# A mixer with its preparation spread over finer slots, and its inputs loaded during an earlier projection

## What was changed

The tiles of the mixer's constants, of its low-rank inputs and of the first group's inputs are now made by a class of their own, ahead of the projections. Their 16 loads (about 3 MB) stand at the head of the projection's load list, ahead of its first weights, and the small VectorE work on them at its tile 4. Two of the 16 r tiles are projected first, then all of k and v, then the other r tiles; before tile 10 the load list takes the first group's k, v, r, low-rank weights and state. In the mixer the preparation steps are given one by one to slots after each batch (20 slots, PREP_AT names ten), not after both batches. The products with brkr alternate between the two chunks of a stack (the two halves of the partitions), and they report in two parts. The first step of the next group's inverse moves from inside the chain to behind the outputs.

```diff
-def project(nc, io, name, dram, tiles, x_hi, x_lo, late=None):
+FIRST_GROUP_AT = 10
+def project(nc, io, name, dram, tiles, x_hi, x_lo, order, late=None, mi=None):
...
         def _(sync):
             if late:
                 sync.dma_start(bias[:], io["b_ada"]).then_inc(bias_loaded, 16)
+            if mi:
+                mi.load_constants(sync, io)
             for r in range(N):
+                if mi and r == FIRST_GROUP_AT:
+                    for s in range(2):
+                        sync.wait_ge(stored[s], 16 * 3 * PAIRS // 2)
+                    mi.load_first_group(sync, io)
                 for slot in range(2):
                     ws.load(sync, r, slot)
                 for m in range(2 * r, min(2 * r + 2, N_LATE)) if late else ():
@@ -371,6 +380,8 @@
                         sync.wait_ge(tile_done, 2 * (m - SLOTS + 1))
...
+            if mi:
+                sync.wait_ge(mi.group_loaded, 16 * 5 * PAIRS)
...
             for r in range(N):
+                if mi and r == 4:
+                    mi.make(dve)
                 for slot in range(2):
...
+PREP_AT = {0: 0, 2: 1, 4: 2, 6: 3, 8: 4, 9: 5, 11: 6, 12: 7, 13: 8, 15: 9}
...
+    def load_constants(self, sync, io):
+        half = lambda f: slice(f * TOK, (f + 1) * TOK)
+        const = lambda dst, src: sync.dma_start(dst, src).then_inc(self.const_loaded, 16)
+        const(self.kv[:, 0], io["dirs"])
+        const(self.low[:].rearrange("p k d t -> p (k d) t"), io["lora"].rearrange("n p t -> p n t"))
+        for dst, src in ((self.ident, "ident"), (self.head_ones, "r_head_ones"), (self.par, "r_par"), (self.ends, "ends"),
+                         (self.stays, "stays")):
+            const(dst[:], io[src])
+        const(self.sel_p[:], io["sel"][:, 2 * OWN_S:])
+        const(self.sel_own[half(0)], io["sel"][0:TOK, OWN_S:2 * OWN_S])
+        const(self.sel_own[half(1)], io["sel"][0:TOK, 0:OWN_S])
+        for f in range(2):
+            const(self.causal[half(f)], io["r_causal"][0:TOK, :, 0:TOK])
+            const(self.eye64[half(f)], io["ident"][0:TOK, 0:TOK])
+            const(self.masks[half(f)], io["r_masks"][0:TOK, 0:LEVELS_DONE + 1, 0:TOK])
+    MADE = 6
+    def make(self, dve):
+        dirs, low = self.kv[:, 0], self.low
+        dve.wait_ge(self.const_loaded, 16 * self.CONSTS)
+        for k in range(2):
+            dve.tensor_tensor(low[:, k], low[:, k], dirs, ALU.mult).then_inc(self.low_done, 1)
+        dve.wait_ge(self.low_done, 2)
+        for k in range(2):
+            dve.tensor_copy(low[LORA:LORA + 1, k], dirs[LORA:LORA + 1]).then_inc(self.made, 1)
+        dve.tensor_scalar(self.par[:, :, 2:3], self.par[:, :, 1:2], -1.0, 1.0, ALU.mult, ALU.add).then_inc(self.made, 1)
+        dve.memset(self.eps[:], KK_EPS).then_inc(self.made, 1)
+        dve.tensor_scalar(self.lm[:, 0:TOK], self.causal[:, 1], -0.5, None, ALU.add).then_inc(self.made, 1)
+        dve.tensor_scalar(self.lm[:, TOK:], self.causal[:, 0], -1.0, 0.5, ALU.mult, ALU.add).then_inc(self.made, 1)
+    def load_first_group(self, sync, io):
+        sync.wait_ge(self.made, self.MADE)
+        for p in range(PAIRS):
+            for dst, src in ((self.kv[:, p, 0], io["kv"][2 * p]), (self.kv[:, p, 1], io["kv"][2 * p + 1]), (self.r_in[:, p], io["r"][p]),
+                             (self.up[:, p], io["w_low"][p]), (self.st[:, 0, p], io["state"][p])):
+                sync.dma_start(dst, src).then_inc(self.group_loaded, 16)
...
                     last.then_inc(mx_out, 1)
-                prep(2 * (level - 1))
+                    prep(4 * (level - 1) + b)
                 for b, stacks in enumerate(BATCHES):
                     done = 2 * (level - 1) + b
                     if level == 1 and b == 0:
@@ -705,7 +776,7 @@
                                 last = pe.matmul(pair_of(level, 1, b)[half(f), at:at + TOK], t_sb[half(f), s, q, :], xt[half(f), s, q, :],
                                                  start=True, stop=True)
                     last.then_inc(add_out, 1)
-                prep(2 * (level - 1) + 1)
+                    prep(4 * (level - 1) + 2 + b)
...
-            for c in chunks_of(s) if s in (4, 5) else (CH_OWN_A, CH_OWN_B) if s == NS - 1 else ():
-                f, slot = c % 2, OUT_SLOT[c]
-                for p, h in PH:
-                    place = (aux[half(f), 0, slot * W:(slot + 1) * W] if slot != SLOT_OWN else pq_bank(s, 1)[half(f), 0:W])[:, unit(p, h)]
-                    pe.matmul(place, brkr[half(f), slot, h, 0, p, :], tok[half(f), c // 2, K_W, unit(p, h)], start=True, stop=False)
-                    last = pe.matmul(place, brkr[half(f), slot, h, 1, p, :], tok[half(f), c // 2, K_V, unit(p, h)], start=False, stop=True)
-            if s == NS - 1:
+            pair = chunks_of(s) if s in (4, 5) else (CH_OWN_B, CH_OWN_A) if s == NS - 1 else ()
+            for p, h in PH if pair else ():
+                for n, kind in ((0, K_W), (1, K_V)):
+                    for c in pair:
+                        f, slot = c % 2, OUT_SLOT[c]
+                        place = (aux[half(f), 0, slot * W:(slot + 1) * W] if slot != SLOT_OWN else pq_bank(s, 1)[half(f), 0:W])[:, unit(p, h)]
+                        last = pe.matmul(place, brkr[half(f), slot, h, n, p, :], tok[half(f), c // 2, kind, unit(p, h)],
+                                         start=(n == 0), stop=(n == 1))
+            if s >= 5:
                 last.then_inc(ro_out, 1)
         def chain_pe(pe, i, c):
             if c == 0:
                 pe.wait_ge(s_first, i + 1)
-                pe.wait_ge(o_in, i + 1)
...
-                prep(2 * (level - 1))
-                prep(2 * (level - 1) + 1)
+                    prep(4 * (level - 1) + b)
+                for b in range(2):
+                    prep(4 * (level - 1) + 2 + b)
...
-            act.wait_ge(ro_out, i + 1)
-            act.activation(o_tok[:, SLOT_F:SLOT_OWN].rearrange("p o n -> p (o n)"), aux[:, 0], ACT.Copy)
+            act.wait_ge(ro_out, 2 * i + 1)
+            act.activation(o_tok[:, SLOT_F:SLOT_OWN].rearrange("p o n -> p (o n)"), aux[:, 0], ACT.Copy).then_inc(o_in, 1)
+            act.wait_ge(ro_out, 2 * i + 2)
             act.activation(o_tok[:, SLOT_OWN], pq_bank(NS - 1, 1)[:, 0:W], ACT.Copy).then_inc(o_in, 1)
...
                         products_dve(dve, i + 1, s)
-                        if s == 4:
-                            first_inverse_dve(dve, i + 1, 0)
                 outputs_dve(dve, i)
-                if more:
-                    first_inverse_dve(dve, i + 1, 1)
+                for b in range(2) if more else ():
+                    first_inverse_dve(dve, i + 1, b)
                 if more:
...
-            const(b_t[:], io["dirs"])
...
+            order = [*range(2 * NJ, 2 * NJ + PAIRS), *range(2 * NJ), *range(2 * NJ + PAIRS, 3 * NJ)]
+            phase(project, nc, io, "kvr", io["w_kvr"], [kvr[n] for n in order], h_hi, h_lo, order, late=(mod, cond_rows), mi=mi)
```

More of the change, by code:

```diff
@@ L91, with __init__ @@
 class WeightStream:
-    def __init__(self, nc, ctx, name, dram):
-        self.dram = dram
+    def __init__(self, nc, ctx, name, dram, order):
+        self.dram, self.order = dram, order
         self.raw = ctx.enter_context(nc.sbuf_tensor(name + "_raw", [P, 2, UK * P], F32))
@@ L108, in load @@
             sync.wait_ge(self.lo_done, 2 * r + slot - 1)
-        sync.dma_start(self.raw[:, slot, :], self.dram[2 * r + slot]).then_inc(self.loaded[slot], 16)
+        sync.dma_start(self.raw[:, slot, :], self.dram[2 * self.order[r] + slot]).then_inc(self.loaded[slot], 16)
     def split_hi(self, act, r, slot):
@@ L337, in in_scan_order @@
             (bank, backward(own, own + OWN_S), slice(n + T_PROMPT, n + T_PROMPT + OWN_S)))
-def project(nc, io, name, dram, tiles, x_hi, x_lo, late=None):
+FIRST_GROUP_AT = 10
+def project(nc, io, name, dram, tiles, x_hi, x_lo, order, late=None, mi=None):
     with ExitStack() as ctx:
         sem = lambda n: nc.alloc_semaphore(name + n)
-        ws = WeightStream(nc, ctx, name + "_w", dram)
+        ws = WeightStream(nc, ctx, name + "_w", dram, order)
         ps = ctx.enter_context(nc.psum_tensor(name + "_ps", [P, 2, 2, 512], F32))
@@ L456, in chunks_of, with __init__ @@
     return tuple(c for c in (2 * s, 2 * s + 1) if c < NCH)
-def rwkv(nc, io, s_stored):
+class MixerInputs:
+    CONSTS = 16
+    def __init__(self, nc, ctx):
+        sb = lambda name, *shape: ctx.enter_context(nc.sbuf_tensor("r_" + name, [P, *shape], F32))
+        self.masks, self.causal = sb("masks", LEVELS_DONE + 1, TOK), sb("causal", 2, TOK)
+        self.ident, self.eye64 = sb("ident", P), sb("eye64", TOK)
+        self.lm, self.head_ones, self.par = sb("lm", 2 * TOK), sb("head_ones", P), sb("par", NJ, 4)
+        self.sel_p, self.sel_own = sb("sel_p", 2 * OWN_P), sb("sel_own", OWN_S)
+        self.ends, self.stays, self.eps = sb("ends", 4), sb("stays", 4), sb("eps", 1)
+        self.low = sb("low", 2, 2, NV)
```

(59 more changed lines are left out.)

## The computation

```python
def _wkv_scan(r, w, k, v, a_vec, b_vec, S0, reverse):
    def step(S, inp):
        r_t, w_t, k_t, v_t, a_t, b_t = inp
        sa = jnp.einsum('bhvk,bhk->bhv', S, a_t)
        S = S * w_t[:, :, None, :] + sa[..., None] * b_t[:, :, None, :] + v_t[..., None] * k_t[:, :, None, :]
        return S, jnp.einsum('bhvk,bhk->bhv', S, r_t)
...
def _layer(...):
    h = _rmsnorm(x, norm1_g) * (1 + sc1) + sh1
    (u_b, u_c, u_x, r, k, v, wd_f, wd_b, ad_f, ad_b, gd, gate_a, gate_b) = jnp.split(h @ w_in, cuts, axis=-1)
    y_a = _short_conv(u_b, u_c, u_x, conv_w, w_out_a, rows)
    y_b, S_fin = _rwkv7(r, k, v, (wd_f, wd_b), (ad_f, ad_b), gd, S0, ...)   # two scans, 32 heads of 64
    merged = jax.nn.sigmoid(gate_a) * y_a + jax.nn.sigmoid(gate_b) * y_b
    x = x + gt1 * (merged @ w_mix)
    h2 = _rmsnorm(x, norm2_g) * (1 + sc2) + sh2
    x = x + gt2 * _peer(h2, w_q, sub_keys, u_tab, v_tab)
```

## Where the time went without the edit

| what | value |
|---|---|
| median of 3 runs | 2908.69 us (2908.28 to 3011.62) |
| the profiled execution, its own time | 2915.62 us |
| span of the slowest core in it | 2913.9 us |
| granted TensorE clock of the cores, mean | 0.921 to 0.928 |
| TensorE busy from 285 to 410 us (projection of k and v) | 120.22 of 125 us, clock 0.97, DMA share 0.70, 241 GB/s |
| TensorE busy from 870 to 920 us (start of the mixer) | 18.00 of 50 us, clock 0.70 |
| TensorE busy from 1080 to 1185 us (one group of the mixer is about 105 us) | 93.24 of 105 us, clock 0.95 |
| start to start of two matmuls of an r tile (48 in a tile), by the timeline | 0.11 us |
| VectorE idle before its first split of the projection of r, k and v | 9.38 us |

### Its profile

One profiled execution on the slowest core, in us unless ns is written; L12 is line 12 of the kernel. 1 busy time (PEld: TensorE's weight loads), 2 busy tenths in 40 slices (PEclk: granted clock), 3 DMA queues, 4 the chain that ended last, 5 costly groups with the idle time before them and its releaser, 6 DMA issues. The chain is left out here.

```text
span 2913.9 us, 61117 instructions; the slowest of 8 cores (2881.3 to 2913.9 us)
## 1 busy us (share of the span) xinstructions
PE 2424.5 (83%) x27494; PEld 2034.7 (70%) x27494; DVE 1409.5 (48%) x2417; ACT 608.9 (21%) x1028; POOL 418.1 (14%) x369
## 2 busy tenths in 40 slices
PE   5228999999873988988989986799889749999997
PEld 2118999999872888888888886799889734444443
DVE  6761677777533555555555563210021574444443
ACT  0031222122232434344344431000000110000001
POOL 0000000000001422322323321000000013322331
PEclk9668999999996999999999997899989879999998
DMA  9613676666553010010010001669958539999995
GB/s 315 215 52 101 233 246 246 245 247 247 191 162 94 25 45 29 18 45 29 18 45 29 18 7 49 213 218 293 302 187 294 181 97 340 339 339 338 338 342 200
DMA packets 105508, 507.92 MB, mean 174 GB/s; under 512 B 21024, under 2 KB 30496, under 8 KB 57376
## 3 DMA queue, kind: packets, MB, share of 16 engines
q1 hardware_dynamic: 74720, 317.75, 32.7%
q0 software_dynamic: 23040, 167.78, 16.8%
q10 hardware_dynamic: 7488, 18.48, 1.6%
HBM read 482.47 MB, written 21.50 MB: 173 GB/s over the span
## 5 line engine op out<-in xcount | busy, mean ns | idle before, releaser
L130 PE MATMUL kvr_ps<-h_hi,kvr_w_hi 128*128 128x320 f32 (+1 forms) x1280 | 309.2, 307 | 40.9 <-DVE kvr_w_lo L119 40.5
L2009 DVE CUSTOM_DVE_ANT_0 e_prod<-e_u,e_h_ps 128x1024 f32<-128x1024 f32 x160 | 195.4, 1221 | 278.2 <-DMA e_u<-in_u_tab,e_ids 264.3
L130 PE MATMUL kvr_ps<-h_lo,kvr_w_hi 128*128 128x320 f32 (+1 forms) x1280 | 305.7, 304 | 0.0
L130 PE MATMUL kvr_ps<-h_hi,kvr_w_lo 128*128 128x320 f32 (+1 forms) x1280 | 305.6, 304 | 0.0
L142 DVE CUSTOM_DVE_ANT_0 kvr_prod<-kvr_ada,cond_rows 128x2048 f32<-128x2048 f32 x128 | 292.9, 2288 | 2.2
L1940 PE MATMUL e_o_ps<-e_v,e_act 128*80 128x512 f32 x640 | 288.2, 593 | 0.5 <-DVE e_act L2000 0.5
L130 PEld LDWEIGHTS kvr_ps<-h_hi,kvr_w_hi 128*128 128x128 f32 x1280 | 221.6, 190 | 49.4 <-issue 29.9
L1071 POOL TENSOR_TENSOR r_m_l<-r_m,r_masks 128x1024 f32<-128x1024 f32 x80 | 167.5, 2109 | 432.4 <-ACT r_m L871 242.8
L130 PEld LDWEIGHTS kvr_ps<-h_hi,kvr_w_lo 128*128 128x128 f32 x1280 | 222.5, 190 | 0.0
L130 PEld LDWEIGHTS kvr_ps<-h_lo,kvr_w_hi 128*128 128x128 f32 x1280 | 222.4, 190 | 0.0
L119 DVE TENSOR_TENSOR kvr_w_lo<-kvr_w_raw,kvr_w_hi 128x1024 fp32r<-128x1024 f32 x96 | 117.4, 1223 | 195.7 <-ACT kvr_w_hi L115 195.7
(11 more groups left out here) (322 smaller groups left out, 4098.4 us busy)
## 6 DMA issues: line engine op xcount, KB each, us to landing
own_w<-in_w_own SPq DMA_DIRECT2D x114, 1024.0 KB, 6.0
kvr_ada<-in_w_ada_rows SPq DMA_DIRECT2D x64, 1024.0 KB, 6.6
kvr_w_raw<-in_w_kvr SPq DMA_DIRECT2D x96, 512.0 KB, 7.2
m_rows<-in_w_ada_rows SPq DMA_DIRECT2D x20, 1024.0 KB, 19.1
s_kv<-kvr_out ACTq DMA_DIRECT2D x32, 416.0 KB, 2.4
r_kv<-s_kv SPq DMA_DIRECT2D x32, 416.0 KB, 4.2
m_ada<-in_w_ada_early SPq DMA_DIRECT2D x12, 1024.0 KB, 20.6
x_in<-in_x SPq DMA_DIRECT2D x16, 320.0 KB, 7.6
```

The source lines that it names most:

```text
L130: last = pe.matmul(out[:, bank, 0:t1 - t0], w, x[:, slot * UK + k, t0:t1], start=(slot == 0 and k == 0 and n == 0), stop=(slot == 1 and k ...
L2009: dve.tensor_tensor_reduce(prod[:], u[:, t % SLOTS, half * HALF_D:(half + 1) * HALF_D], h_ps[:, half, :], 1.0, 0.0, ALU.mult, ALU.add, sco ...
```

## Forecast, written ahead of the run

TensorE was taken to set the mixer's pace, busy some 93 of a group's 105 us. The terms, -50 - 17 + 10 - 3 = -60 us, gave 2849 us; with a higher clock the likeliest was 2840 us, range 2800 to 2880.

## On the chip

About level: a run takes 0.44% less time than it did.

The changed kernel takes 2898.63 us (median of 7 runs) where the kernel before, run beside it, takes 2908.28 us. The ratio is 0.9956, with a 95% interval of 0.9942 to 0.997: faster by 9 to 17 us, some 13 us, and within 2%. The forecast was 2840 us. The profiled execution's span is 2896.8 us (2913.9 before).

What follows compares the result with a forecast made beforehand.

Steps and rivals of the forecast that it cites:

- the sum: Whole kernel: the forecast's terms added, -50 - 17 + 10 - 3 = -60 us, or 2849 us.
- the largest term: Mixer, products with brkr: alternating two quarters saves 5.5 to 6.9 us a group, 44 to 55 us in 8 groups.
- the spreading of the preparation over finer slots: Mixer's inverse: removes some of 17.3 us waiting, but steps stand too close for ScalarE's exponentials; counted as 10 us lost.
- the move of the loads: Mixer's start and projection: about 25 us of waiting go, 12 and 10 us are added; gain 3 us.
- the 22 us counted: Projection: 12 us for some 3 MB ahead of the first weights, 10 us for VectorE beside two early r tiles.
- moving the first part of the next inverse out of it: Mixer's chain: TensorE waits 19.5 us for VectorE's step there; moving it away gives back 17 us.
- The higher clock: After the mixer's first wait: granted clock of 0.70 likely higher once that wait is gone; likeliest time 2840 us.

## Looking back

### Why the prediction was wrong

The measured time is some 13 us below the kernel before, where 68 were forecast (60 by the sum). The direction was right and the size was not.

The main cause is the largest term: 44 to 55 us for alternating the products with brkr between two halves of the array. It was worked out from 0.112 us per record, a line's busy time divided by its count. Two lines of code alternate there and each one's busy time holds the other's, so the time was counted twice: from start to start the records are 0.058 us apart. Alternating brings them to 0.030 us, so the mechanism was right; but with that order alone in the kernel before, the stretch from solve to chain got shorter by 1.6 us a group, 13 us in all. The step that failed is this price of a record: the term was put at 50 us and gave 13.

The second is the spreading of the preparation over finer slots. It was counted as 10 us lost, with ScalarE's exponentials as the reason. With the ten steps put back behind both batches and all else as changed, the kernel ran at a ratio of 0.9885 instead of 0.9956: the spreading costs 20 us. The inverse of each of seven groups took 62.6 us with it and 58.6 without; 1.8 us at the first carry were its gain. Nearly all of the loss is TensorE's waiting in the inverse, 6.4 us a group instead of 2.7 in the mean of the cores. The longest wait behind this is a matter of VectorE's list, not of ScalarE alone: the scaling of a_t stands ahead of the inverse's own additions and waits there for an exponential, and TensorE waits 3.3 us behind it. With that step two slots earlier, and the three before it one or two, the inverse took 60.4 us and the ratio was 0.989. Only about half of what the inverse gained there is less waiting (5.1 us a group instead of 6.4, in the mean of the cores); the rest came with a higher granted clock, whose reason is open. The prediction looked at how far the steps stand apart on TensorE and ScalarE, and not at what each step, once inside a level, holds back on VectorE.

The third is the move of the loads, forecast as a gain of 3 us. Alone it makes the kernel 8.4 us slower (ratio 1.0029). At the mixer's start 28.0 us of waiting became 6.0, a saving of 22 us where 25 were forecast. The projection pays more than the 22 us counted. The waits in it grew by 21 us: 15 ahead of its first product (12.7 became 27.5), 7 behind the first tiles, and 10.2 in one stall, which the sum had left out, where the first group's ten loads stand ahead of the next tile's weights; late in the projection 9 to 11 us of waiting went away. Besides, the granted clock in the 40 us after the first matmul is 0.79 instead of 0.94 (mean of cores 0 to 3). Giving out the loads in small portions, with bytes and tile order kept, did not bring the time back (0.9938, overlapping 0.9956): the wait ahead of the first product was again as short as in the kernel before, but TensorE then waited 17 us between the first tiles, and the clock there fell to 0.66. What share the bytes and the two short r tiles at the head have in this stays open.

The chain was forecast well: moving the first part of the next inverse out of it was to give 17 us. TensorE's 19.5 us wait behind it is gone. With the preparation in the old slots, the chain took 2.8 us a group less than with the order of products alone (25.8 to 23.0), 20 us in seven groups, and the stretch before it 1.0 us less (17.9 to 16.9), 7 us. These 7 us were in no term. They are the size of a wait that the profile puts down to "issue", 1.0 us a group ahead of the chain's first product, which is gone where the products with brkr report in two parts; that the report took it away was not tried alone.

By the runs' parts: -13 (order of products) -27 (chain and report in two) +20 (spreading) +8 (loads) = -12 us, near the measured 13; the forecast was -50 - 17 + 10 - 3. The first two parts are read from traces, the last two from times.

The range, 2800 to 2880 us, did not hold the time. It rested on the first term, whose lower bound, 44 us, was still over three times what that order gave.

The higher clock that was to take the time below the sum did not come: in the 50 us from the mixer's first product the granted clock is 0.72 in the mean of the cores with the constants there early and 0.74 without, and the mean over the whole program is 0.921 to 0.927 in the cores after and 0.921 to 0.928 before.

Two figures ahead of the prediction were read wrongly, and no term hangs on them: a group of the kernel before takes 109.2 us from start to start, not about 105, and VectorE's idle time before its first split of the projection of r, k and v is 23.08 us; 9.38 us is the idle time before the third.

### What to carry to other kernels

Cost a row of small matmuls by the distance from start to start in the timeline. Busy time over count was too high in both places where it was used here: 0.114 us against 0.058 where two lines of code alternate, and 0.040 against 0.032 in the inverse's products. Before a step is moved to a finer slot, read the list of every engine that takes part in it: a step that waits holds back what stands behind it, also on engines with half their time idle. An early load is not free because its engine has time: it pays in the load list's order, and where TensorE is near its limit there, as here, 22 us saved in one phase cost 30 in another. When an edit shortens a stretch, compare waits and clock apart: here half of a gain that looked like less waiting was clock.

### What the runs showed of the hardware

- Loads cost SyncE 0.43 to 1.67 us each to give out, and not by size: one of 1664 KB took 0.43 us, one of 64 KB 1.67; sixteen took 12.9 us.
- 64x64 fp32 records that stay in one quarter of the array start 0.058 us apart, and 0.030 us apart when two quarters alternate, both in stretches with a granted clock of 1. The page "TensorEngine Tiling (Array Packing)" of the Trainium skill, section Key Properties, says that tiles operate independently and different tiles can work in parallel; the trace agrees, by a factor of 1.9.
- A VectorE operation on two tensors (128x832) takes 1.01 us alone and 2.78 us while GpSimd multiplies tensors; the one that began 0.2 us before GpSimd's kept its 0.98 us. The page "GPSIMD Engine Reference" of the Trainium skill, section Specifications, says that its SBUF interfaces are shared with VectorE, with contention for VectorE's instructions with two SBUF inputs among others; the trace agrees, with those durations.
- In the projection's first 40 us the granted clock, a mixture of the levels 1.2 and 2.4 GHz, was 0.94 where TensorE had no wait between the first tiles, 0.79 with some 7 us of waits there, and 0.66 with 14 to 19 us (means of cores 0 to 3). The wait ahead of the first product did not decide it: it was some 12 us in the first and the last case and 23 in the second.
